# A decoder layer: the last modulation vector in two slots, with three rows sooner

**Profile.** How to read it: one execution, slowest core, us unless ns; L and a number is a source line. 1 busy time by engine, 2 the same in 40 slices (tenths; PEclk the granted TensorE clock), 3 DMA queues, 4 the chain that set the end, 5 groups by cost and what they waited for, 6 DMA issues and landing times.

```text
span 1820.7 us, 22744 instructions
## 1 busy us (share of the span) xinstructions
PE 1665.5 (91%) x8167; PEld 959.9 (53%) x8167; DVE 956.5 (53%) x1290; ACT 506.7 (28%) x862; POOL 83.4 (5%) x125
## 2 busy tenths in 40 slices
PE   1169999999999899889999999999999999999983
PEld 1157878788777677754434443344433444344341
DVE  5977888775456677633343334434343333434227
ACT  1034444453435243332112221122112221122121
POOL 5000000100000100200000000000000000000000
PEclk8579999999899999989999999999999999999996
DMA  9969998996466766697999999999999999999963
GB/s 388 419 246 336 374 343 329 342 352 223 145 225 206 270 248 236 207 351 284 416 427 427 427 427 427 427 427 427 427 427 427 427 427 427 427 427 427 425 254 133
DMA packets 131842, 637.78 MB, mean 350 GB/s; under 512 B 12138, under 2 KB 13602, under 8 KB 68018
## 3 DMA queue, kind: packets, MB, share of 16 engines
q1 hardware_dynamic: 117408, 562.07, 76.4%
q0 software_dynamic: 10448, 71.64, 10.9%
q10 hardware_dynamic: 3938, 3.40, 0.5%
HBM read 634.94 MB, written 2.13 MB: 350 GB/s over the span
## 4 chain that ended last, share of the span: by engine, by line
PE 80%; DMA 9%; DVE 8%; issue 1%; ACT 1%; ACTq 1%; DVEq 0%; SPq 0%
PE bank L1010 23%; PE bank L1057 12%; PE bank L689 9%; PE bank L690 9%; PE bank L691 9%; PE bank L987 7%; DMA late<-in_w_up 5%; PE bank L1044 4%; DMA raw<-in_w_ada 4%; DVE acc L1472 3%; PE bank L646 2%; DVE acc_a L1527 2%; PE bank L999 1%; DVE raw_lo L1512 1%; PE bank L798 1%
## 5 line engine op out<-in xcount | busy, mean ns | idle before, releaser
L1906 DVE SCALAR_TENSOR_TENSOR out_acc<-bank,comb,out_acc 128x512 f32<-128x512 f32 x264 | 185.8, 746 | 425.7 <-PE bank L1044 425.7
L690 PE MATMUL bank<-raw_lo,hT_hi 128*128 128x512 f32 x704 | 279.3, 397 | 0.0
L1057 PE MATMUL bank<-late,act 128*64 128x512 f32 x1056 | 252.2, 609 | 2.0 <-DVE act L1924 2.0
L1371 ACT ACTIVATE tok_ab<-bank,shift_col,gain_col 128x128 f32<-128x128 f32 (+1 forms) x288 | 106.6, 451 | 350.3 <-PE bank L987 311.7
L1010 PE MATMUL bank<-raw,tok_b 128*64 128x512 f32 x816 | 186.3, 598 | 0.2
L1512 DVE TENSOR_TENSOR raw_lo<-raw,w_hi_a 128x1024 fp32r<-128x1024 f32 x104 | 129.4, 1254 | 100.7 <-ACT w_hi_a L1133 100.7
L1133 ACT ACTIVATE w_hi_a<-raw 128x1024 fp32r<-128x1024 f32 x104 | 110.2, 1061 | 254.1 <-PE bank L691 177.3
L1010 PE MATMUL bank<-raw,tok_ab 128*64 128x512 f32 x768 | 173.9, 594 | 0.0
L1133 ACT ACTIVATE w_hi_b<-raw 128x1024 fp32r<-128x1024 f32 x104 | 109.9, 1061 | 158.9 <-PE bank L691 152.1
L1512 DVE TENSOR_TENSOR raw_lo<-raw,w_hi_b 128x1024 fp32r<-128x1024 f32 x104 | 129.4, 1264 | 44.2 <-ACT w_hi_b L1133 43.7
L690 PEld LDWEIGHTS bank<-raw_lo,hT_hi 128*128 128x128 f32 x704 | 133.6, 190 | 30.2
(11 more groups left out here) (302 smaller groups left out, 1807.6 us busy)
## 6 DMA issues: line engine op xcount, KB each, us to landing
late<-in_w_down SPq DMA_DIRECT2D x132, 1024.0 KB, 18.8
raw<-in_w_gate SPq DMA_DIRECT2D x99, 1024.0 KB, 17.2
raw<-in_w_up SPq DMA_DIRECT2D x99, 1024.0 KB, 19.2
raw<-in_w_in SPq DMA_DIRECT2D x72, 1024.0 KB, 7.0
raw<-in_w_ada POOLq DMA_DIRECT2D x40, 1024.0 KB, 5.7
late<-in_w_gate SPq DMA_DIRECT2D x33, 1024.0 KB, 16.9
late<-in_w_up SPq DMA_DIRECT2D x33, 1024.0 KB, 18.9
raw<-in_w_ada SPq DMA_DIRECT2D x32, 1024.0 KB, 7.3
```

What stands on the lines that cost most here:

```text
L690: pe.matmul(o, a_hi, lo, start=False, stop=False)
L1057: last = pe.matmul(bank[half * SLOTS:(half + 1) * SLOTS, 2 + n // 2, :], act[:, c, :], ring[GU + c][:, n, :], start=(c == 0), stop=(c == F ...
L1371: last = act_.activation(dst(k), src[:, :, c, :], ACT.Identity, scale=gain_col[:, k:k + 1], bias=shift_col[:, k:k + 1])
L1906: dve.scalar_tensor_tensor(out=o, in0=bank[:, banks[half], :], scalar=comb[:, tb, bass.ds(X, 1)], in1=o, op0=ALU.mult, op1=ALU.add).then_i ...
```

**Timings so far.**

- median of 3 runs: 1819.63 us (1817.77 to 1824.89)
- profiled execution, its own time: 1822.44 us
- profiled execution, its span: 1820.7 us
- TensorE busy: 1665.5 us (91%)
- VectorE busy: 956.5 us (53%)
- granted TensorE clock, mean: 0.953
- chain that ended last: TensorE 80%, DMA 9%, VectorE 8%
- idle time of VectorE ahead of `ada2` for its transfer: 29.9 us, 7 times
- `w_ada` row by GpSimd, issue to landing, median: 5.7 us

**Task.**

```python
cond = silu(c)
mod = cond @ w_ada + b_ada
sh1, sc1, g1, sh2, sc2, g2 = split(mod, 6)
h = x * (1 + sc1) + sh1
z = h @ w_in                      # 2048 x 9224, float32
y_a = chunked_sgu(gelu(u_a), gelu(v_a), ...)       # from columns of z
y_b = forgetting_attention(q_b, k_b, v_b, f_b, b_f)
merged = sigmoid(g_a) * (y_a @ w_proj_a) + sigmoid(g_b) * (y_b @ w_proj_b)
x = layer_norm(ALPHA * x + (1 + g1) * (merged @ w_o), ...)
h = x * (1 + sc2) + sh2
x = layer_norm(ALPHA * x + (1 + g2) * moe_top4_of_32(h), ...)
```

**Modification.** In the projections rows 57 to 63 alternate between the old slot (`raw[0]`) and a new tile `ada_c` in the memory of the attention's `tmp`. Rows 48 to 56 stay in one slot. Groups 14 and 16 have two rows and one row more, and groups 18, 19 and 21 one row less each; the loads' positions in GpSimd's order follow from that.

```diff
@@ -143,6 +143,7 @@
         acc1 = place("acc1", [P, 2, D], at=o_zG)
         ada_b = place("ada_b", [P, D], at=o_zG + 8 * KB)
         acc_b = place("acc_b", [P, D], at=o_zG + 24 * KB)
+        ada_c = place("ada_c", [P, D], at=o_tmp + 4 * KB)
         xT = place("xT", [P, KD, SEQ], at=o_acc)
         raw_lo = [place(f"raw_lo{u}", [P, KPU, COLS], F32R, at=(2 + u) * 8 * KB) for u in range(4)]
         fl = place("fl", [P, TB * HEADS])
@@ -368,7 +369,7 @@
         n_rows = 6
 
 
-        ADA_COUNT = (4, 4, 4, 4, 4, 3, 3, 3, 3, 4, 4, 4, 4, 0, 0, 2, 2, 2, 3, 3, 2, 2)
+        ADA_COUNT = (4, 4, 4, 4, 4, 3, 3, 3, 3, 4, 4, 4, 4, 0, 2, 2, 3, 2, 2, 2, 2, 1)
         ADA_FIRST = [sum(ADA_COUNT[:g]) for g in range(len(ADA_COUNT))]
         HALVES = 8
 
@@ -381,14 +382,18 @@
         def lo_half(n):
             return raw_lo[n // 2 % 4][:, (n % 2) * 2:(n % 2) * 2 + 2, :]
 
+        ALONE = range(3 * KD, ADA_FIRST[GA + GG])
+
         def ada2_slot(i):
-            return 1 if i % 2 and i < 3 * KD else 0
+            return 1 if i % 2 and i not in ALONE else 0
 
         def ada2_fill(i):
-            return i // 2 + 1 if i < 3 * KD else 3 * KD // 2 + (i - 3 * KD) + 1
+            return sum(ada2_slot(j) == ada2_slot(i) for j in range(i + 1))
 
         def ada2_tile(i):
-            return ada_b[:, :] if ada2_slot(i) else flat(raw[0])
+            if not ada2_slot(i):
+                return flat(raw[0])
+            return ada_b[:, :] if i < 3 * KD else ada_c[:, :]
 
         def acc_of(v):
             return acc_b if v == 1 else acc_a
@@ -594,9 +599,9 @@
                 for i in range(first, last):
                     if i == 1:
                         pool.wait_ge(ada1_cols, 1)
-                    if i >= 3 * KD:
+                    if i in ALONE:
                         pool.wait_ge(ada2_done, i)
-                    elif i >= 2:
+                    elif i >= 2 and ada2_fill(i) > 1:
                         pool.wait_ge(ada2_done, i - 1)
                     pool.dma_start(ada2_tile(i), ada_unit(i % KD, 2 + i // KD)).then_inc(ada2_landed[ada2_slot(i)], 16)
 
@@ -604,7 +609,7 @@
             preset(2)
             ada2_loads(2 * KD + 2, 3 * KD + 1)
             preset(3)
-            ada2_loads(3 * KD + 1, ADA_FIRST[GM] + 1)
+            ada2_loads(3 * KD + 1, ADA_FIRST[GM])
             pool.wait_ge(scores_done, 8)
             pool.wait_ge(oT_copied, 8)
             pool.wait_ge(oT_lo, 8)
@@ -612,14 +617,14 @@
             for t in range(TB):
                 pool.dma_start(g1_row[:, t, :].rearrange("p (i f) -> p i f", i=2),
                                mod_vector(0)[2 * t:2 * t + 2].partition_broadcast(P)).then_inc(row_in["g1"], 16)
-            ada2_loads(ADA_FIRST[GM] + 1, ADA_FIRST[GM + 1] + 1)
+            ada2_loads(ADA_FIRST[GM], ADA_FIRST[GM + 1])
             for col, src in ((sc2_col, mod_vector(2)), (sh2_col, mod_vector(1)), (ln1g_col, columns(A["ln1_g"][0, :])),
                              (ln1b_col, columns(A["ln1_b"][0, :]))):
                 pool.dma_start(col[:, :].rearrange("p (n k) -> p n k", n=4), src.rearrange("n (p k) -> p n k", k=KPU)).then_inc(cols_in, 16)
             pool.dma_start(rw[:, :, :].rearrange("p (u k) e -> p u (k e)", k=KPU),
                            A["router_w"][0].rearrange("(u p k) e -> p u (k e)", k=KPU, p=P)).then_inc(row_in["rw"], 16)
             pool.dma_start(rb_row[:, :], A["router_b"][0:1, :]).then_inc(row_in["rb"], 16)
-            ada2_loads(ADA_FIRST[GM + 1] + 1, 4 * KD)
+            ada2_loads(ADA_FIRST[GM + 1], 4 * KD)
             pool.wait_ge(merged_done, 2 * NPROJ)
             pool.dma_start(bdown[:, :], A["b_down"][0]).then_inc(row_in["bdown"], 16)
             pool.wait_ge(mod_stored, 4 * 64)
@@ -1660,7 +1665,10 @@
             los(13, 1, 2)
             gate_u(4, 8)
             los(13, 2, 8)
-            los(14, 0, 8)
+            los(14, 0, 6)
+            ada2(ADA_FIRST[14])
+            los(14, 6, 8)
+            ada2(ADA_FIRST[14] + 1)
             los(15, 0, 1)
             dve.wait_ge(cum_copied, 2)
             score(0, 0, 4)
@@ -1674,7 +1682,7 @@
             ada2(ADA_FIRST[15] + 1)
             for u in range(4):
                 los(16, 2 * u, 2 * u + 2)
-                if u < 2:
+                if u < ADA_COUNT[16]:
                     ada2(ADA_FIRST[16] + u)
             oT_lo_part(0)
             los(17, 0, 2)
```

**Forecast.** TensorE, with stops, was taken to bound the kernel. Projections -12.8 us, first two rows issued together +1, stop ahead of the second scores +3.2: net -8.6 us, about 1811 us, range 1805 to 1817.

**Outcome.** New time over old: 0.9978, so close to no change.

| | before | changed |
|---|---|---|
| median of 22 runs each | 1822.51 us (1817.77 to 1826.06) | 1818.11 us (1812.56 to 1821.03) |
| ratio | | 0.9978, 95% interval 0.9971 to 0.9986 |
| profiled execution, span | 1820.7 us | 1816.4 us |

The change makes the kernel 0.22% faster, about 4.0 us. The 8.6 us that were forecast would be a ratio of 0.9953, and 1818.1 us lies above the range. The kernel before ran 2.9 us longer in these 22 runs than in the first three, so the ratio is the number to go by: with it the first median of 1819.63 us would give 1815.6 us, inside the range, and the miss is in the gain, 4.0 us in place of 8.6.

What follows compares the result with a forecast made beforehand.

Steps and rivals of the forecast that it cites:

- the price of the third row in group 16: Group 16: late third row delays the attention output's low parts; TensorE stops about 3.2 us before its second scores.
- an unlikely way to slower: Stop ahead of second scores drops TensorE's clock for a whole group: another 22.4 us, about 1833 us; slower 0.05.
- The second slot removes the waits of the projections: Projections: VectorE waits for no transfer ahead of a merge; 82.8 us becomes 69.9 us, all 12.8 us back.
- The crowd at the start of the projections: Start of projections: first two rows issued together beside the gate rows, costing about 1 us of the gain.
- a late weight tile: Crowded transfers might delay a weight tile; named as part of the likelier spread, no size given.
- Rows in group 14 fall into idle time: Group 14: the rows moved there fall into VectorE's idle time; no cost in the sum.

**Why the prediction was wrong.**

The forecast was 8.6 us less, 1811 us in a range of 1805 to 1817; measured were 0.9978 (0.9971 to 0.9986) of the time before, 4.0 us less, at 1818.1 us. Its direction held. The step that failed is the price of the third row in group 16, which stands ahead of the low parts of the attention output: "a stop of about 3.2 us". The sum took the stop at its idle time alone; with the slower clock around it the row's place cost 7.3 us in the timed runs and 8.9 us in the trace.

**The main cause, shown.** The third row waits 3.30 us for its transfer, the low parts of the attention output stand behind it on VectorE, and TensorE stops 2.73 us before its second scores. The stop itself was forecast well (3.2 us). What the clock does around it was left out of the sum. TensorE's granted clock is at 0.99 in the idle time, falls to 0.50, its lower level of 1.2 GHz, as the scores begin, and stays there through the scores and into the products behind them: it is low for about 20 us, from 534.3 to 554.7 us, where the kernel before has it low for about 7 us, from the last part of the scores on. From 500 to 565 us the clock is 0.84 in place of 0.95, which is (0.95 - 0.84) x 65 = 7 us by estimate. With the stop, 8.9 us are lost between TensorE's arrival at the scores and the first product of the projections, 5.7 us more than forecast. The forecast did name a falling clock, but as an unlikely way to slower, with a price of 22.4 us, and gave the likely case none.

With that one row put behind the low parts, all work and transfers kept, the kernel took 0.9938 (0.9925 to 0.9951) of the time before, so the place of one VectorE instruction costs 0.0040 or 7.3 us (about 4.6 to 10 us by the two intervals), more than the 2.73 us of idle time. With two rows in group 16 in place of three it took 0.9944 (0.9924 to 0.9963). All three traces that have the stop (the changed kernel, the one with its first row ahead of the gate rows, and the one with the rows moved in one slot) show 0.84 from 500 to 565 us; the five without it show 0.89 to 0.95. How long the clock is low without a stop varies from trace to trace (about 7 to 14 us of span), so 7.3 us from the timed runs is the better number. That the part of it beyond the idle time is clock is read from these eight traces, not from the timed runs, which show no stages.

The Trainium skill, "TensorE: Matmul & The Clock Gate", section "Part 1: The HAM clock gate (the "warmup" mystery)", says that the clock has two states, that the halved one is the default, and that activity releases it. The rows agree on the two levels: full stretches stand at 0.50 or 1.00, and the ones between hold a change. They also show PE "5.00 busy" in a stretch of 5 us with the clock at 0.50: while the float32 score products ran without a gap the clock stayed low, and in all eight traces it came back only in the float32r products behind them.

**The second slot removes the waits of the projections: right.** The forecast was that VectorE waits for no row ahead of a merge, and that the path of 82.8 us from the first merge's transposes to the last one's shrinks to 69.9 us; it measures 69.6 us in the changed kernel. There every row of the last vector in the projections starts without idle time, TensorE's stops of 3.7 and 3.2 us at the merges are gone and so is the slower clock behind them (1.00 from 565 to 700 us, 0.96 before). With the slot added alone to the kernel before, the projections up to the last transposes took 103.2 us in place of 116.3 us. These 13.1 us answer to the 12.8 us forecast. The timed ratio of that kernel is 0.9937 (0.9924 to 0.9950), 11.5 us less.

**The crowd at the start of the projections: seen, mis-sized.** The forecast took off "about 1 us" because the first two rows are issued together beside the gate rows. It named a late weight tile as a risk, but not the five small transfers and the router's weights, which the change also brings there (from 581.31 us on, where they went out from 605.88 us on before). The changed kernel's projections took 106.6 us, 3.4 us over 103.2: a weight tile took 17.4 us to land, and TensorE stopped 3.3 us for it. So the error of this term is 2.4 us in the trace; against the 11.8 us net that was forecast, the projections gave 9.7. In the two other traces with two slots and both rows behind the gate rows the stop was 0.9 and 1.3 us, and in all three with two slots and one row ahead of them it was nothing. But in time the row ahead brought nothing that can be told from zero: the changed kernel with it took 0.9992 (0.9980 to 1.0004) of the time before, and with two rows in group 16 the ratios are 0.9935 with it and 0.9944 without. The Trainium skill, "DMA: Bandwidth & Descriptors", section "Queues, rings and completion order", says that a DMA engine takes turns between the queue rows that have work. The trace fits this: GpSimd's rows and SyncE's weight tile were both under way from 584 us, and each took longer, 15.6 us for the slowest row and 17.4 us for the tile, against a median of 5.6 us for all rows of the changed kernel and at most 7.6 us for a tile at that point before. No run here isolates the turns themselves.

**Rows in group 14 fall into idle time: right.** They start at 464.18 and 472.11 us, and TensorE waits for nothing there. The traced execution even gained 2.8 us on the kernel before between the first and the second scores (0.9 us behind at the start of the one, 1.95 us ahead on coming to the other), because the clock fell for less time at the first scores (0.97 from 440 to 500 us, against 0.91). That is luck of this execution, and not the change's: the other kernels with the same rows up to there show 0.91 in four traces and 0.97 in one. Without it the traces would show less of a gain.

**What the moved rows are worth.** Moved alone, in one slot, they gave 1.0003 (0.9990 to 1.0017): the merges came in time, and the new stop took it back. Beside a second slot they have nothing left to gain: the slot gives 0.9937 by itself, and 0.9938 with all rows moved and the third one of group 16 behind the low parts. So the whole change got 0.9978 where its one half alone gets 0.9937. The forecast added up both halves' effects without asking what each brings alone; 0.9978 - 0.9937 = 0.0041, or 7.5 us, is what the moved rows cost here, and within the intervals the 7.3 us of the row's place account for it.

The sum of the traces, from the 8.6 us forecast: 5.7 us more lost at the second scores, 2.1 us less won in the projections, 2.8 us won at the first scores and 0.7 us won in other places leave 4.3 us, the difference of the spans. In the timed runs, which average over such luck, the gain is 4.6 us short of the forecast, and the row's place at 7.3 us in place of 3.2 us makes up 4.1 us of it.

**What to carry to other kernels.**

Price a stop of TensorE with the clock behind it, from a stop at the same kind of work in the trace: here 2.7 us idle ahead of float32 products cost 7.3 us, and stops of 3.7, 3.2 and 0.9 us ahead of transposes and float32r products cost 13.1 us together, clock included. Before moving filler work to an earlier stage, look what stands behind it in that engine's order, and put it behind the last instruction that the bottleneck engine waits for: here that was worth 7.3 us for one instruction. When a change has two parts that aim at the same wait, ask what the second brings once the first is in.

**What the runs showed of the hardware that was not expected.**

The granted clock can stay at 1.2 GHz while TensorE is busy without a gap: 12 matmuls in 5 us at 0.50 through the whole of 540 to 550 us in the changed kernel. In all eight traces the clock falls at both score stages, with or without a stop ahead of the scores: mostly in the middle of them, in two traces within 1 us behind the first ones, and with a stop from 1.6 us ahead of their start to 0.3 us behind it. A stop goes with more time lost (10.4 us from 500 to 565 us in all three traces with one, 3.3 to 7.2 us in the five without). And programs whose order is the same up to 500 us lost either 1.8 us or 5.4 us of clock from 440 to 500 us (0.03 or 0.09 x 60 us). These 3.6 us by chance are nearly the size of the whole gain of this change, so the gain is read from the timed runs and not from two traces.
